# A decoder block on eight cores: chunk 0 of the weights moved whole between the halves of x, with K and V multiplied by halves

## The chip, the cores and the metric

The kernel runs on the 8 cores of one Trainium2 chip. Each core computes one block of 128 of the 1024 tokens, with the tokens before it that its window and its convolution need; no core talks to another. The metric is device time in microseconds of the slowest core: 243.99 us, the median of 3 runs (243.37 to 244.43).

## The reference

```python
h = rmsnorm(x, g_mix)
pu, pv, q, k, v, gate_a, gate_b = split(h @ w_in)          # 512, 512, 512, 128, 128, 1024, 1024
y_a = gelu(pu) * (W_s @ rmsnorm(gelu(pv)) + b_s)           # chunks of 128 positions, 4 groups, W_s lower triangular
y_b = sliding_window_attention(q, k, v, sinks, rel_bias)   # 8 heads, 2 kv heads, window 128, bias by bucket of distance
x = x + (sigmoid(gate_a) * (y_a @ w_pa) + sigmoid(gate_b) * (y_b @ w_pb)) @ w_out
up = causal_depthwise_conv(rmsnorm(x, g_ffn) @ w_up)       # width 3, 2 x 2816 channels
gate, val = split(up)
x = x + (silu(gate) * val) @ w_down
return rmsnorm(x, g_final)                                 # float32, d_model 1024
```

`rmsnorm(x)` scales every position by one number. The kernel therefore multiplies the weights with `h = x * g_mix` that is not yet normalised, and scales the products by that row of numbers (`r1`) when it reads them out.

## The kernel before

**Layout and tiling.** x stands transposed: 1024 features are 8 tiles (`k` = 0 to 7) of 128 partitions, and 258 positions (`EXT`) are the columns. It is loaded in two halves, `xt[:, 0:4]` and `xt[:, 4:8]` (`XPARTS = 2`, `XK = 4`), each with its own semaphore `s_x[i]`. All weights are one stream of units of 128 x 1024 float32 (512 KB); two units make a chunk, and chunk `c` goes to buffer `c % 8` of `raw`. The units come in this order: K, V (chunk 0), q (chunks 1 and 2), pv (chunks 3 and 4), pu (5 and 6), gates (from 7), mixers, w_out, then the FFN's. A unit of the plain kind is 8 matmuls (`tile`, L925), and each float32 matmul stands in the trace as two records. pv and the down projection are done as three products of split numbers instead (`product`, L899 to L901): ScalarE makes `w_hi` (L460), VectorE makes `w_lo` (L614), and PE waits for `s_lo`.

**Order.** The order on each queue is written out by hand, one program per engine. SyncE (L396 to L408) issues: first half of x, `rb` and `brow` (the bias table and its bucket rows), K's weights, second half of x, V's weights, chunks 1 and 2. Then it waits for `s_rrow` (the bias rows that VectorE copies out of PSUM), stores them to DRAM, and goes on with chunks 3 to 5, `wsT`, chunk 6, the load of `band` and chunk 7. From chunk 8 on, each load waits until PE has used the buffer.

**TensorE's opening.** 12 warm-up matmuls of ones (L943); the small products of the gMLP rows (L948, L950); `WARMUP2` = 9 more warm-ups (L952); K, tile by tile as VectorE makes `h` (`s_h`); the bias rows (L958), which need `brow_r`; V; then the sums of squares by a matmul with ones (L965, L967), which need `ssq1`; then the two q pairs, the transposes of v, and pv.

**VectorE's opening** (L632 to L660). `brow_r`, the copy of `brow` (L634); `nsink`; `h` tile by tile, 8 instructions (L640), each half behind its half of x; one `tensor_reduce` over all 8 tiles of `sq` into `ssq1` (L643); `rrow` (L645); `h_lo` (L649); `msr` and `ms1`; the row of `r1`; then K and V out of PSUM. ScalarE squares each half of x as it comes (L470), makes `h_hi`, and then `w_hi` for pv.

Of the kernel before, what the change touches and what calls it, by code (L numbers as in the profile page):

```python
# [121 lines left out]
def hybrid_block(nc, x, params, weights, g_sgu, w_s, b_s, rel_bias, bucket_rows, g_final, out):  # L122
    ctx = ExitStack()
    with ctx:
# [239 lines left out]
        def landed(eng, u):  # L364

            c = u // 2
            eng.wait_ge(s_raw[c % RAW], 16 * (c // RAW + (c % RAW > 0)))

# [16 lines left out]
        def _(sp):  # L385
# [9 lines left out]

            sp.dma_start(xt[:, 0:XK, :], x[:, 0:XK, :]).then_inc(s_x[0], 16)  # L396
            sp.dma_start(rb[0:NBUCKET, :], rel_bias).then_inc(s_rb, 16)
            sp.dma_start(brow[0:NBUCKET + 1, :], bucket_rows).then_inc(s_rb, 16)
            sp.dma_start(raw[:, 0, U_K, :], weights[0, :, U_K, :]).then_inc(s_kv[U_K], 16)
            sp.dma_start(xt[:, XK:KD, :], x[:, XK:KD, :]).then_inc(s_x[1], 16)  # L400
            sp.dma_start(raw[:, 0, U_V, :], weights[0, :, U_V, :]).then_inc(s_kv[U_V], 16)
            load(1)
            load(2)
            sp.wait_ge(s_rrow, 1)
            sp.dma_start(scratch.rearrange("(c e) h -> c (e h)", e=RB), rrow[0:NROW // RB, :]).then_inc(s_bout, 16)
            for c in range(3, 6):
                load(c)
# [201 lines left out]
        def _(dve):  # L609
            def lo(first, end):  # L610

                for i in range(first, end):
                    dve.wait_ge(s_hi, i + 1)
                    dve.tensor_tensor(w_lo[:, i % RING, :], raw_of(SPLIT[i]), w_hi[:, i % RING, :].bitcast(F32),  # L614
                                      ALU.subtract).then_inc(s_lo, 1)
# [19 lines left out]
            dve.wait_ge(s_par, 16)
            dve.tensor_scalar(nsink[:, :], par[:, C_SINK:C_SINK + NS], -1.0, None, ALU.mult)
            for k in range(KD):
                if k % XK == 0:
                    dve.wait_ge(s_x[k // XK], 16)
                dve.tensor_scalar(h[:, k, :], xt[:, k, :], par[:, C_GMIX + k:C_GMIX + k + 1], None,  # L640
                                  ALU.mult).then_inc(s_h, 1)
            dve.wait_ge(s_sq, XPARTS)
            dve.tensor_reduce(ssq1[:, :], sq[:, :, :].rearrange("p k n -> p n k"), AX_X, ALU.add).then_inc(s_ssq, 1)  # L643
            dve.wait_ge(s_bm, 1)
            dve.tensor_copy(rrow[0:NROW // RB, :], aux[0:NROW // RB, BIAS, 0:RB * NH]).then_inc(s_rrow, 1)  # L645
            for half in range(2):
# [249 lines left out]
        def _(pe):  # L896
# [54 lines left out]
            for _ in range(WARMUP2):  # L951
                pe.matmul(aux[:, VT, 0:P], ones[:, :], ones[:, :], start=True, stop=True)  # L952
            pe.wait_ge(s_kv[0], 16)
            tile(U_K, ps[:, slot("k"), 0:EXT], h, slice(0, EXT), ready=s_h).then_inc(s_unit, 1)
            pe.wait_ge(s_rb, 32)
# [4 lines left out]
            mm.then_inc(s_bm, 1)  # L960
            pe.wait_ge(s_kv[1], 16)
            tile(U_V, ps[:, slot("v"), 0:EXT], h, slice(0, EXT)).then_inc(s_unit, 1)
            pe.wait_ge(s_gmc, 1)
# [18 lines left out]
            for i in range(KA):  # L982
                pe.wait_ge(s_lo, i + 1)
                if i == 0:
                    pe.wait_ge(s_hlo, 2)
                for k2 in range(2):
                    k = 2 * i + k2
                    cols_w = slice(k2 * AW, (k2 + 1) * AW)
                    for b in range(2):
                        cols = slice(b * P, (b + 1) * P)  # L990
                        mm = product(ps[:, slot(f"pv{b}"), :], h_hi[:, k, cols], h_lo[:, k, cols],
                                     w_hi[:, i % RING, cols_w], w_lo[:, i % RING, cols_w], k == 0, k == KD - 1)
                mm.then_inc(s_unit, 1)
# [226 lines left out]
```

## Time and profile before

| | |
|---|---|
| median of 3 runs | 243.99 us (243.37 to 244.43) |
| the profiled execution's own time | 242.94 us |
| its span, core 1 (slowest) | 241.2 us |
| spans of cores 0 to 7 | 239.7, 241.2, 239.0, 240.8, 240.6, 239.7, 239.1, 241.2 us |
| busy in core 1 | PE 97%, VectorE 48%, ScalarE 35%, GpSimd 1% |
| moved by DMA | 62.63 MB, mean 260 GB/s |

The span of a core runs from its first to its last instruction; the execution's own time is 1.7 us above the longest span. Times in the rows are microseconds from the start of the core's span. The page is of core 1; other cores' rows are named as such.

### The profile page before, as it was taken

What the parts mean: (1) busy time and instruction counts of PE and PEld (TensorE: products, weight loads), DVE (VectorE), ACT (ScalarE), POOL (GpSimd) and SP (SyncE); (2) the same over time, 40 slices, a digit from 0 to 9 for tenths busy, and PEclk for the clock granted to TensorE, in tenths of its full rate; (3) what the DMA queues carried; (4) which work ended last, traced back from release to release, by engine and by line L of the source; (5) the groups of instructions that cost most, each with busy time, mean ns of one, the idle gap of its engine ahead of it and who ended that gap; (6) DMA issues with size and microseconds to landing.
All of it is one profiled execution on the core that took longest, in us unless ns stands there. A gap on an engine that the chain in (4) does not pass through costs nothing.

```text
span 241.2 us, 4249 instructions; the slowest of 8 cores (239.0 to 241.2 us)
## 1 busy us (share of the span) xinstructions
PE 233.0 (97%) x1700; PEld 213.3 (88%) x1700; DVE 116.4 (48%) x284; ACT 83.7 (35%) x181; POOL 3.6 (1%) x13
## 2 busy tenths in 40 slices
PE   8989999999999999999999999999999999999990
PEld 8769987998997999999999998989999898999980
DVE  0288830279910113322457567546754464654753
ACT  2240513323613130000105644624454343436542
POOL 1001010100000000000000000000000000000000
PEclk9999999999999999999999999999999999999997
DMA  6966999999998488789997686999889899860002
GB/s 178 313 228 194 325 308 303 357 338 323 360 330 323 162 245 292 246 259 213 308 344 293 224 312 221 331 287 307 293 319 319 262 322 302 308 240 0 1 0 90
DMA packets 9642, 62.63 MB, mean 260 GB/s; under 512 B 1256, under 2 KB 1549, under 8 KB 2454
## 3 DMA queue, kind: packets, MB, share of 16 engines
q1 hardware_dynamic: 9324, 62.07, 77.8%
q10 hardware_dynamic: 298, 0.27, 0.5%
q8 instruction: 14, 0.23, 0.4%
q14 instruction: 6, 0.05, 0.1%
HBM read 61.81 MB, written 0.54 MB: 258 GB/s over the span
## 4 chain that ended last, share of the span: by engine, by line
PE 92%; DMA 4%; DVE 1%; SPq 1%; ACT 0%; issue 0%; DVEq 0%
PE ps L925 70%; PE aux L899 4%; PE aux L901 4%; PE aux L900 4%; DMA xt<-in_x 4%; PE ps L901 2%; PE ps L899 2%; PE ps L900 2%; PE aux L1000 1%; PE aux L1019 1%; PE aux L1009 1%; PE ps L1033 1%; PE aux L958 0%; PE aux L1109 0%; ACT yt L599 0%; PE ps L1053 0%
## 5 line engine op out<-in xcount | busy, mean ns | idle before, releaser
L925 PEld LDWEIGHTS ps<-h2r,raw 128*128 128x128 f32 x640 | 75.3, 190 | 3.5
L925 PE MATMUL ps<-h2r,raw 128*128 128x130 f32 x640 | 78.2, 278 | 0.0
L925 PE MATMUL ps<-h,raw 128*128 128x130 f32 (+1 forms) x480 | 63.0, 286 | 1.6 <-DVE h L640 1.6
L925 PEld LDWEIGHTS ps<-h,raw 128*128 128x128 f32 x480 | 58.0, 190 | 5.5 <-DVE h L640 2.0
L614 DVE TENSOR_TENSOR w_lo<-raw,w_hi 128x1024 fp32r<-128x1024 f32 x26 | 31.6, 1224 | 38.8 <-ACT w_hi L460 38.7
L460 ACT ACTIVATE w_hi<-raw 128x1024 fp32r<-128x1024 f32 x26 | 27.0, 1052 | 10.8 <-DMA raw<-in_weights 10.8
L828 DVE SCALAR_TENSOR_TENSOR conv<-ps,par,conv 128x128 f32<-128x128 f32 x80 | 22.4, 342 | 0.0
L576 ACT ACTIVATE conv<-conv 128x128 f32<-128x128 f32 x22 | 6.8, 310 | 44.7 <-DVE conv L828 44.7
L899 PE MATMUL aux<-w_hi,f_lo 128*128 128x512 f32 x44 | 18.1, 412 | 0.0
L900 PE MATMUL aux<-w_lo,f_hi 128*128 128x512 f32 x44 | 17.3, 394 | 0.0
L901 PE MATMUL aux<-w_hi,f_hi 128*128 128x512 f32 x44 | 17.3, 394 | 0.0
L570 ACT ACTIVATE conv<-ps,par 128x128 f32<-128x128 f32 x40 | 15.9, 447 | 2.2 <-PE ps L925 2.0
L925 PE MATMUL ps<-mrg,raw 128*128 128x130 f32 x128 | 15.7, 279 | 0.0
L925 PEld LDWEIGHTS ps<-mrg,raw 128*128 128x128 f32 x128 | 14.9, 190 | 0.8 <-issue 0.2
L712 DVE TENSOR_TENSOR gate<-ps,r 128x260 f32<-128x260 f32 x8 | 3.4, 424 | 19.0 <-PE ps L925 19.0
L553 ACT ACTIVATE sq<-xn 128x260 f32<-128x260 f32 x4 | 1.7, 420 | 27.9 <-DVE xn L781 27.9
L901 PEld LDWEIGHTS aux<-w_hi,f_hi 128*128 128x128 f32 x44 | 8.2, 187 | 2.0
L900 PEld LDWEIGHTS aux<-w_lo,f_hi 128*128 128x128 f32 x44 | 8.3, 188 | 1.6
L899 PEld LDWEIGHTS aux<-w_hi,f_lo 128*128 128x128 f32 x44 | 8.3, 188 | 1.6
L925 PE MATMUL ps<-yt,raw 128*128 128x130 f32 x64 | 8.1, 279 | 0.0
L925 PE MATMUL ps<-yb,raw 128*128 128x130 f32 x64 | 8.1, 279 | 0.0
L925 PEld LDWEIGHTS ps<-yt,raw 128*128 128x128 f32 x64 | 7.5, 190 | 0.4
(147 smaller groups left out, 188.7 us busy)
## 6 DMA issues: line engine op xcount, KB each, us to landing
raw<-in_weights SPq DMA_DIRECT2D x55, 1024.0 KB, 8.0
xt<-in_x SPq DMA_DIRECT2D x2, 516.0 KB, 7.3
raw<-in_weights SPq DMA_DIRECT2D x2, 512.0 KB, 8.9
band<-band_rows SPq DMA_DIRECT2D x1, 1024.0 KB
gfin<-in_g_final SPq DMA_DIRECT2D x1, 512.0 KB, 9.3
out_dram<-outbuf SPq DMA_DIRECT2D x1, 352.0 KB, 2.9
wsT<-in_w_s SPq DMA_DIRECT2D x1, 256.0 KB, 13.3
out_dram<-outbuf ACTq DMA_DIRECT2D x1, 160.0 KB, 2.7
```

The source lines that it names most:

```text
L460: act.activation(w_hi[:, i % RING, :], raw_of(SPLIT[i]), ACT.Copy).then_inc(s_hi, 1)
L570: act.activation(conv[:, p % NC_BUF, e, :], up_of(p)[:, e, HALO:TOK], ACT.Identity, scale=par[:, w + 2:w + 3], bias=par[:, w + 3:w + 4]).t ...
L576: act.activation(t, t, ACT.Silu).then_inc(s_si, 1)
L614: dve.tensor_tensor(w_lo[:, i % RING, :], raw_of(SPLIT[i]), w_hi[:, i % RING, :].bitcast(F32), ALU.subtract).then_inc(s_lo, 1)
L712: dve.tensor_tensor(dst, pair_of(job), over2(r1[:, P:EXT]), ALU.mult).then_inc(done, 1)
L828: op = dve.scalar_tensor_tensor(out=c, in0=up_of(p)[:, e, tap:tap + P], scalar=par[:, w:w + 1], in1=c, op0=ALU.mult, op1=ALU.add)
L899: pe.matmul(dst, s_lo_ap, m_hi_ap, start=first, stop=False)
L900: pe.matmul(dst, s_hi_ap, m_lo_ap, start=False, stop=False)
L901: return pe.matmul(dst, s_hi_ap, m_hi_ap, start=False, stop=last)
L925: mm = pe.matmul(dst, w_tile(u, at0 + k), acts[:, k, cols], start=k == 0, stop=k == kn - 1)
L1000: mm = pe.matmul(aux[:, 2 * g + h // 2, (h % 2) * 2 * P:(h % 2 + 1) * 2 * P], q_sb[rows, h, HALO:TOK], k_sb[rows, 0:2 * P], start=True, st ...
L1009: mm = pe.transpose(aux[:, 2 * g + b, h * P:(h + 1) * P], sc[:, g, h, b * P:(b + 1) * P], ident[:, :])
```

## The change

Chunk 0 (K and V together) is loaded by one transfer of 1024 KB between the two halves of x, and `rb` and `brow` come behind the second half of x. Chunk 3 is issued ahead of the wait for `s_rrow`. PE waits for all of chunk 0, multiplies K's and then V's tiles 0 to 3, and then K's and V's tiles 4 to 7; the bias rows are multiplied behind V. VectorE folds the squares half by half and adds the two, and copies `brow` behind `h`, and `rrow` behind `h_lo`. The first unit of pv is made, and waited for, in two column halves. There is one warm-up matmul more.

```diff
-WARMUP2 = 9
+WARMUP2 = 10
@@ landed
-            eng.wait_ge(s_raw[c % RAW], 16 * (c // RAW + (c % RAW > 0)))
+            eng.wait_ge(s_raw[c % RAW], 16 * (c // RAW + 1))
@@ SyncE
             sp.dma_start(xt[:, 0:XK, :], x[:, 0:XK, :]).then_inc(s_x[0], 16)
+            load(0)
+            sp.dma_start(xt[:, XK:KD, :], x[:, XK:KD, :]).then_inc(s_x[1], 16)
             sp.dma_start(rb[0:NBUCKET, :], rel_bias).then_inc(s_rb, 16)
             sp.dma_start(brow[0:NBUCKET + 1, :], bucket_rows).then_inc(s_rb, 16)
-            sp.dma_start(raw[:, 0, U_K, :], weights[0, :, U_K, :]).then_inc(s_kv[U_K], 16)
-            sp.dma_start(xt[:, XK:KD, :], x[:, XK:KD, :]).then_inc(s_x[1], 16)
-            sp.dma_start(raw[:, 0, U_V, :], weights[0, :, U_V, :]).then_inc(s_kv[U_V], 16)
             load(1)
             load(2)
+            load(3)
             sp.wait_ge(s_rrow, 1)
             sp.dma_start(scratch...).then_inc(s_bout, 16)
-            for c in range(3, 6):
+            for c in range(4, 6):
                 load(c)
@@ ScalarE, hi
+                    if i == 0:
+                        act.activation(w_hi[:, 0, 0:AW], raw_of(SPLIT[0])[:, 0:AW], ACT.Copy).then_inc(s_hi_half, 1)
+                        act.activation(w_hi[:, 0, AW:D], raw_of(SPLIT[0])[:, AW:D], ACT.Copy).then_inc(s_hi, 1)
+                        continue
@@ VectorE, lo (the same by halves, s_lo_half and s_lo), and the opening
+            dve.wait_ge(s_par, 16)
+            dve.tensor_scalar(nsink...)
+            def gain_x(i):
+                dve.wait_ge(s_x[i], 16)
+                for k in range(i * XK, (i + 1) * XK):
+                    dve.tensor_scalar(h[:, k, :], xt[:, k, :], par[...], None, ALU.mult).then_inc(s_h, 1)
+            def fold_x(i, dst):
+                dve.wait_ge(s_sq, i + 1)
+                dve.tensor_reduce(dst, sq[:, i * XK:(i + 1) * XK, :].rearrange("p k n -> p n k"), AX_X,
+                                  ALU.add).then_inc(s_part, 1)
+            gain_x(0)
+            fold_x(0, ssq1[:, :])
+            gain_x(1)
             dve.wait_ge(s_rb, 32)
             dve.tensor_copy(brow_r[0:NBUCKET + 1, ::-1], brow[0:NBUCKET + 1, :]).then_inc(s_br, 1)
-            (nsink, h for k in 0..7, one tensor_reduce of sq, rrow)
+            fold_x(1, msr[:, :])
+            dve.wait_ge(s_part, 2)
+            dve.tensor_tensor(ssq1[:, :], ssq1[:, :], msr[:, :], ALU.add).then_inc(s_ssq, 1)
             (h_lo, two halves)
+            dve.wait_ge(s_bm, 1)
+            dve.tensor_copy(rrow...).then_inc(s_rrow, 1)
@@ TensorE
-            pe.wait_ge(s_kv[0], 16)
-            tile(U_K, ps[:, slot("k"), 0:EXT], h, slice(0, EXT), ready=s_h).then_inc(s_unit, 1)
+            landed(pe, U_K)
+            for part in range(XPARTS):
+                for u, job in ((U_K, "k"), (U_V, "v")):
+                    for k in range(part * XK, (part + 1) * XK):
+                        if u == U_K:
+                            pe.wait_ge(s_h, k + 1)
+                        mm = pe.matmul(ps[:, slot(job), 0:EXT], w_tile(u, k), h[:, k, :], start=k == 0, stop=k == KD - 1)
+                    if part == XPARTS - 1:
+                        mm.then_inc(s_unit, 1)
             pe.wait_ge(s_rb, 32)
             pe.wait_ge(s_br, 1)
             (bias rows)
-            pe.wait_ge(s_kv[1], 16)
-            tile(U_V, ps[:, slot("v"), 0:EXT], h, slice(0, EXT)).then_inc(s_unit, 1)
@@ TensorE, pv
-                pe.wait_ge(s_lo, i + 1)
-                if i == 0:
+                if i:
+                    pe.wait_ge(s_lo, i + 1)
+                else:
                     pe.wait_ge(s_hlo, 2)
                 for k2 in range(2):
+                    if i == 0:
+                        pe.wait_ge(*((s_lo, 1) if k2 else (s_lo_half, 1)))
```

## Rows read from the trace of the kernel before

**Rows 1.** The page, part 1: busy time, share of the span, instructions.

```profile
PE 233.0 (97%) x1700; PEld 213.3 (88%) x1700; DVE 116.4 (48%) x284; ACT 83.7 (35%) x181; POOL 3.6 (1%) x13
```

**Rows 2.** Timeline of core 1, opening: start us, us, engine, line, op, tiles, count.

```profile
5.90 0.35 DVE L634 COPY u_t<-brow 33x384 f32<-33x384 f32 x1 [4.98 <-DMA brow<-in_bucket_rows]
...
7.61 2.27 PE L952 MATMUL aux<-ones 128*128 128x128 f32 x18
...
9.72 1.91 PE L925 MATMUL ps<-h,raw 128*128 128x258 f32 x8
...
12.80 1.15 DVE L640 TENSOR_SCALAR h<-xt,par 128x258 f32<-128x258 f32 x4 [5.42 <-DMA xt<-in_x]
...
13.21 2.01 PE L925 MATMUL ps<-h,raw 128*128 128x258 f32 x8 [1.58 <-DVE h L640]
...
13.90 3.90 DVE L643 TENSOR_REDUCE ssq<-sq 128x258 f32<-128x2064 f32 x1
...
17.82 2.34 DVE L649 TENSOR_TENSOR h_lo<-h,h_hi 128x1024 fp32r<-128x1024 f32 x2
...
20.68 7.88 PE L925 MATMUL ps<-h,raw 128*128 128x130 f32 x64
```

**Rows 3.** Chain that ended last, core 1, in order of time: start, us, what.

```profile
15.22 1.14 PE aux L958 x6
16.36 3.69 PE ps L925 x16
20.05 0.43 PE aux L965 x2
20.48 0.34 PE aux L967 x4
```

**Rows 4.** Timeline of core 0: second half of x, K without a gap, q pairs.

```profile
9.91 3.65 PE L925 MATMUL ps<-h,raw 128*128 128x258 f32 x16
...
10.06 1.15 DVE L640 TENSOR_SCALAR h<-xt,par 128x258 f32<-128x258 f32 x4 [2.29 <-DMA xt<-in_x]
...
19.02 7.88 PE L925 MATMUL ps<-h,raw 128*128 128x130 f32 x64
```

**Rows 5.** Timeline of core 7: second half of x, q pairs, first two w_lo of pv.

```profile
12.59 1.15 DVE L640 TENSOR_SCALAR h<-xt,par 128x258 f32<-128x258 f32 x4 [3.75 <-DMA xt<-in_x]
...
20.47 7.88 PE L925 MATMUL ps<-h,raw 128*128 128x130 f32 x64
...
27.14 2.36 DVE L614 TENSOR_TENSOR w_lo<-raw,w_hi 128x1024 fp32r<-128x1024 f32 x2 [1.09 <-ACT w_hi L460]
```

**Rows 6.** Core 1 by stretches: us, busy of PE, PEld, DVE, ACT, POOL, PEclk, DMA share, GB/s.

```profile
0.00:12.80 12.80, 10.58 (x55) 9.51 (x55) 1.54 (x7) 3.17 (x6) 0.96 (x9) 1.00 0.84 253
4.00:12.00 8.00, 7.63 (x43) 6.55 (x42) 1.48 (x6) 1.68 (x4) 0.00 (x0) 1.00 1.00 302
12.00:14.00 2.00, 0.79 (x4) 0.70 (x5) 1.20 (x5) 1.20 (x2) 0.00 (x0) 1.00 1.05 377
18.00:20.00 2.00, 2.00 (x11) 1.74 (x10) 2.00 (x2) 0.00 (x0) 0.00 (x0) 1.00 0.28 34
```

**Rows 7.** Issues of core 1: SyncE's issue of V at 3.09, its time to landing.

```profile
3.09 0.43 SPq L401 DMA_DIRECT2D raw<-in_weights  x1
...
raw<-in_weights SPq DMA_DIRECT2D x1, 512.0 KB, 10.9
```

**Rows 8.** The same of core 7.

```profile
3.09 0.91 SPq L401 DMA_DIRECT2D raw<-in_weights  x1
...
raw<-in_weights SPq DMA_DIRECT2D x1, 512.0 KB, 12.8
```

**Rows 9.** Timeline of core 1: VectorE's first use of the band.

```profile
50.22 0.74 DVE L732 TENSOR_SCALAR band<-band,par 128x1024 f32<-128x1024 f32 x1
```

**Rows 10.** Core 1: TensorE's last matmul, and stretches behind it (columns as in rows 6).

```profile
235.31 0.39 PE L901 MATMUL aux<-w_hi,f_hi 128*128 128x512 f32 x1
...
236.00:237.00 1.00, 0.00 (x0) 0.00 (x0) 0.54 (x2) 0.43 (x2) 0.30 (x1) 1.00 0.06 16
...
239.00:240.00 1.00, 0.00 (x0) 0.00 (x0) 0.00 (x0) 0.00 (x0) 0.00 (x0) 0.50 1.01 388
```

More of the change, by code:

```diff
@@ L243, in hybrid_block @@
         s_lo = sem("unit_lo_made")
+        s_hi_half = sem("first_unit_half_hi_made")
+        s_lo_half = sem("first_unit_half_lo_made")
         s_unit = sem("unit_multiplied")
@@ L267, in hybrid_block @@
         s_ssq = sem("x_squares_added")
+        s_part = sem("x_squares_folded")
         s_sum = sem("x_squares_summed")
@@ L612, in lo @@
                 for i in range(first, end):
+                    if i == 0:
+                        dve.wait_ge(s_hi_half, 1)
+                        dve.tensor_tensor(w_lo[:, 0, 0:AW], raw_of(SPLIT[0])[:, 0:AW], w_hi[:, 0, 0:AW].bitcast(F32),
+                                          ALU.subtract).then_inc(s_lo_half, 1)
+                        dve.wait_ge(s_hi, 1)
+                        dve.tensor_tensor(w_lo[:, 0, AW:D], raw_of(SPLIT[0])[:, AW:D], w_hi[:, 0, AW:D].bitcast(F32),
+                                          ALU.subtract).then_inc(s_lo, 1)
+                        continue
                     dve.wait_ge(s_hi, i + 1)
@@ L632, in _ @@
             dve.memset(one[:, :], 1.0).then_inc(s_one, 1)
+            dve.wait_ge(s_par, 16)
+            dve.tensor_scalar(nsink[:, :], par[:, C_SINK:C_SINK + NS], -1.0, None, ALU.mult)
+            def gain_x(i):
+                dve.wait_ge(s_x[i], 16)
+                for k in range(i * XK, (i + 1) * XK):
+                    dve.tensor_scalar(h[:, k, :], xt[:, k, :], par[:, C_GMIX + k:C_GMIX + k + 1], None,
+                                      ALU.mult).then_inc(s_h, 1)
+            def fold_x(i, dst):
[5 more added lines that the diff above has]
+            gain_x(1)
             dve.wait_ge(s_rb, 32)
             dve.tensor_copy(brow_r[0:NBUCKET + 1, ::-1], brow[0:NBUCKET + 1, :]).then_inc(s_br, 1)
[L635 to L645, printed above, removed]
+            fold_x(1, msr[:, :])
+            dve.wait_ge(s_part, 2)
+            dve.tensor_tensor(ssq1[:, :], ssq1[:, :], msr[:, :], ALU.add).then_inc(s_ssq, 1)
             for half in range(2):
@@ L650, in _ @@
                                   ALU.subtract).then_inc(s_hlo, 1)
+            dve.wait_ge(s_bm, 1)
+            dve.tensor_copy(rrow[0:NROW // RB, :], aux[0:NROW // RB, BIAS, 0:RB * NH]).then_inc(s_rrow, 1)
             dve.wait_ge(s_sum, 1)
@@ L982, in _ @@
             for i in range(KA):
-                pe.wait_ge(s_lo, i + 1)
-                if i == 0:
+                if i:
+                    pe.wait_ge(s_lo, i + 1)
+                else:
                     pe.wait_ge(s_hlo, 2)
                 for k2 in range(2):
+                    if i == 0:
+                        pe.wait_ge(*((s_lo, 1) if k2 else (s_lo_half, 1)))
                     k = 2 * i + k2
```

1 line of the change is left out of this document (removed).

## The prediction

> **What bounds the kernel now.** The page comes first: PE is busy for 97% of core 1's span [rows 1], so a change pays only where TensorE waits. The timelines of several cores, set beside their spans, say when it stops waiting. Core 1 starts its first q pair at 20.68 us [rows 2], core 0 at 19.02 [rows 4], core 7 at 20.47 [rows 5]; their spans in the table are 241.2, 239.7 and 241.2, so that 220.5, 220.7 and 220.7 us are left behind that start. Early or late, a core takes the same from there. The time is **the start of the q pairs on the slowest core, plus 220.6**, and the change can act only ahead of it, unless it makes a new wait behind it.
>
> Now the timeline and the chain up to there, on core 1. K's tiles 0 to 3 run at 9.72, straight behind the warm-ups. The second half of x lands at 12.80 (VectorE's idle of 5.42 us ends with it), and PE resumes at 13.21 with tiles 4 to 7, after 1.58 us of idle [rows 2]. From there it has no gap: 2.01 for the half of K, 1.14 for the bias rows, 3.69 for V, 0.43 and 0.34 for the sums of squares [rows 2, 3]. From landing to q pairs that is 20.68 - 12.80 = 7.88 us. On core 0 the second half of x is there at 10.06, K's 16 records run in one piece of 3.65 us, and TensorE doesn't wait [rows 4]. What makes a core slow is a late second half of x: 12.80 on core 1, 12.59 on core 7 [rows 5].
>
> **The opening after the change, as a sum.** PE's first real matmul now waits for all of chunk 0. Call its landing C, and that of the second half of x T. Behind C stand parts 0 of K and V (8 tiles) and parts 1 (8 tiles), twice the 3.69 us of V now, the bias rows 1.14 and the sums 0.77 [rows 3]: 9.29, and about 0.1 for the release, my guess, as a landing with one instruction of VectorE between costs 0.41 [rows 2]. The q pairs start no earlier than **C + 9.4**. Behind T stand VectorE's first tile 0.41, the half of K 2.01, the half of V 1.85, bias rows and sums 1.91: no earlier than **T + 6.2**. The later of the two counts.
>
> If T alone bound, the change would save 7.88 - 6.2 = 1.7 us at the same landing, as V's first half is no longer behind it. But K's first half is no longer ahead of C: those 1.91 us at 9.72 ran while the second half of x was on its way, and now wait for V's weights too. In the queue chunk 0 ends nearly where the second half of x ends now: 516 + 1024 = 1540 KB up to its end, where 516 + 1 + 49.5 + 512 + 516 = 1594.5 KB stood. With C = 12.80 the q pairs would start at 22.2, 1.5 us later than 20.68.
>
> **How much earlier than 12.80 is C?** Two gains, both from rates. The 54.5 KB less take 0.15 us at 377 GB/s. And K and the second half of x, 1.05 MB in rows of 4 KB, moved between 4 and 12 us, at 302 GB/s, where the stretch from 12 to 14, mostly of chunks with rows of 8 KB, had 377 [rows 6]: 3.5 us at the one, 2.8 at the other, 0.7 less. How much of that is the size of the rows and how much the start of the run, no row tells. I take both, 0.85 us, so C = 11.95. The bounds are wide: nothing gained (12.80) at one end, and at the other a landing at 10.06 as on core 0 [rows 4], 2.7 us earlier.
>
> A caution stands in the rows. By 12.80 core 1 had moved 12.80 x 253 GB/s = 3.2 MB [rows 6], twice what stands in the queue up to the end of x. The other half belonged to V and the chunks behind. So the landing is not bytes over rate; a few lagging DMA engines set it. The Trainium skill ("DMA: Bandwidth & Descriptors", the section on why a DMA increments its semaphore by 16) has the mechanism: a DMA runs on up to 16 engines that finish independently, and only the full 16 mean landed. The trace agrees, with V landed at 3.09 + 10.9 = 14.0, only 1.2 us behind x [rows 7]. By that rule one transfer of 1 MB ahead of PE's first matmul waits for the slowest engine over twice the bytes of K, and if the lag follows the bytes nothing of the 0.85 is gained: the sum would be rival A's.
>
> **T.** It moves to where V ends now, with 516 + 1024 + 516 KB ahead of its end: 14.0 on core 1 [rows 7], 15.9 on core 7 (3.09 + 12.8 [rows 8]). On core 1 T + 6.2 = 20.2, below C + 9.4 = 21.35. On core 7 it is 22.1 with nothing gained and 21.2 with the 0.85, beside 12.59 - 0.85 + 9.4 = 21.1 from C. T binds there at most by a hair.
>
> **The other edits.** Each has its cover, and I cost them at nothing.
> - The fold by halves: `ssq1` is ready at 13.90 + 3.90 = 17.8, and PE comes for it at 20.05 [rows 2, 3], so nothing waits for it now. After the change VectorE needs behind T 1.15 for `h`, 0.35 for `brow`, half of 3.90 for the second fold and some 0.4 for the add (its tile of `h` takes 1.15 / 4 = 0.3): T + 3.9, where PE arrives at T + 5.4. Without that cover the loss is the difference. The first fold lies in VectorE's idle of 5.42 us.
> - `brow` behind x: VectorE is through with its copy at T + 1.5, PE asks at T + 4.3. The transfer has till then.
> - `rrow` behind `h_lo`: `h_lo` takes 2.34 [rows 2], so it ends near T + 6.3, and the wait for the bias rows of PE ends at T + 5.4. SyncE, behind its wait for `rrow`, stores it and issues chunks 4 and 5, `wsT`, chunk 6 and the band near 21 instead of 18. Chunk 3 leaves ahead of that wait now, and can move at 18 to 20 us, where the queue had 34 GB/s [rows 6]; so chunks 3 and 4 are there no later than before. The band is first touched at 50.22 [rows 9], with over 20 us of cover. `msr` stands behind `rrow` on VectorE and comes at most 0.3 us late; PE meets its chain again behind 7.88 us of q pairs.
> - pv's first unit by halves: PE gets there on core 7 at 20.47 + 7.88 = 28.35, and the first `w_lo` is done at 27.14 + 1.2 = 28.3 [rows 5]: no wait, but by nothing. An earlier q would meet chunk 3 there as the next wait. With chunk 3 issued early it is gone, and the halves have nothing left to shorten; their price is one more fixed cost on two idle engines.
> - One more warm-up is 2.27 / 9 = 0.25 us [rows 2], inside PE's wait for C.
>
> Net on the slowest core: 9.4 - 7.88 = +1.5, less 0.85: **+0.65 us**. The profiled execution of 242.94 would be 243.6. It stood 1.05 below the median of the runs, so I forecast 243.99 + 0.65 = **244.6 us**.
>
> **The rivals.**
> - *A, the landing is no earlier* (slower). Chunk 0 lands on the slowest core where the second half of x did; q starts at 22.2, +1.5, 245.5 us. It makes the kernel slower by what can be told when less than 0.3 of the 0.85 is gained. For it: the engines that lag on core 1, and the 15.9 of core 7, by which T + 6.2 alone would give 22.1. Against it: fewer bytes and longer rows ahead of C.
> - *B, chunk 0 lands early everywhere* (faster). If the lag comes with the number of rows and the two small transfers, it goes with them: C = 10.06 as on core 0 gives q at 19.5, and T of 14.0 less 0.85 gives 19.4. That is -1.2, 242.8 us; it is faster than now from C = 11.3 on. Against it: two cores whose same place in the queue landed after 12.5.
> - *C, the clock.* The warm-ups end at 9.9, with one more at 10.1, so PE idles 1.9 to 2.7 us ahead of C. The granted clock stayed 1.00 through the 1.58 us of idle now [rows 2, 6]. 0.50, the level of 1.2 GHz, stands at 239 to 240 us, behind the last matmul at 235.31; at 236 to 237 it was still 1.00 [rows 10]. If it fell here, parts 0 would take 3.7 us more: 248.3 us. The Trainium skill ("TensorE: Matmul & The Clock Gate", Part 1) states that an idle TensorE is gated to 1.2 GHz; the end of this trace agrees, and by it the sum is this rival's.
> - *D, a new wait behind the q pairs*, from transfers 3 us late: the distance from q to the end grows by about 1 us. Against it stand the 20 us of cover.
>
> **Chances.** A measurement of this kernel can tell about 0.5%, 1.2 us, from no change. The forecast, within that, 0.60; A 0.22; B 0.13; C 0.04; D 0.01. Faster is B, 0.13; slower is A, C and D, 0.27. The range, 242.8 to 246.2, reaches from B's time to A's with 0.7 more for a tail like core 7's; some 0.15 is left outside.
>
> **What would show it.** Right: on the slowest cores the first L925 starts 1.5 to 3 us behind the warm-ups, released by chunk 0; its 32 records of K and V run to the bias rows with hardly a gap for `h`; q starts near 21.3, and 220.6 us follow. The fold and `rrow` release nothing on PE. Wrong: a gap of PE inside K and V (T binds); q below 20.5 on all cores (B); a granted clock below 1.00 there (C); or a distance from q to the end other than 220.6, which would mean that the change acts where I saw nothing.

## The result, and the profile after

The changed kernel takes **247.04 us**, the median of 7 runs (244.88 to 251.03), beside 244.26 us for the kernel before in the same series (7 runs, 243.37 to 245.7). The ratio is 1.0105, with an interval of 1.0062 to 1.0147: slower by about 1%, and outside the range of 242.8 to 246.2. Ratios here leave out executions near 265 or 279 us, in which some cores stood at a granted clock near 0.81 for 160 us or more, except where every execution of a kernel was one.

The profiled execution took 247.04 us too, with these spans:

```profile
core 0: 241.0 us, clock 0.995
core 1: 240.5 us, clock 0.999
core 2: 245.1 us, clock 0.976
core 3: 245.3 us, clock 0.978
core 4: 240.9 us, clock 0.993
core 5: 243.3 us, clock 0.988
core 6: 240.8 us, clock 0.993
core 7: 244.0 us, clock 0.989
```

Cores 0, 1, 4 and 6 stay below the 241.2 us of the slowest core before; the other four are late and show a lower clock. Core 7 is the plain case. Its opening, from the timeline (start, duration, engine, line, tiles, count, idle time and what ended it):

```profile
1.22 0.42 SPq L395 DMA_DIRECT2D raw<-in_weights  x1
...
1.62 0.38 ACTq L471 DMA_DIRECT2D par<-in_params  x1
1.69 0.43 SPq L400 DMA_DIRECT2D xt<-in_x  x1
...
7.65 2.50 PE L978 MATMUL aux<-ones 128*128 128x128 f32 x20
...
11.95 0.17 DVE L648 TENSOR_SCALAR nsink<-par 128x10 f32<-128x10 f32 x1 [11.03 <-DMA par<-in_params]
12.03 1.14 DVE L654 TENSOR_SCALAR h<-xt,par 128x258 f32<-128x258 f32 x4
...
12.53 8.89 PE L985 MATMUL ps<-h,raw 128*128 128x258 f32 x32 [2.38 <-DVE h L654]
...
18.31 0.43 DVE L670 TENSOR_TENSOR ssq<-ssq,msr 128x258 f32<-128x258 f32 x1
...
22.49 0.70 PE L996 MATMUL aux<-ssq,ones 128*128 128x258 f32 x2
...
23.39 0.80 PE L951 MATMUL ps<-h,raw 128*128 128x130 f32 x5
```

and the transfers of the opening with their time from issue to landing:

```profile
raw<-in_weights SPq DMA_DIRECT2D x1, 1024.0 KB, 8.7
xt<-in_x SPq DMA_DIRECT2D x1, 516.0 KB, 11.1
par<-in_params ACTq DMA_DIRECT2D x1, 102.0 KB, 10.3
```

Chunk 0 is there at 1.22 + 8.7 = 9.9 us, two microseconds earlier than forecast and before the warm-ups end. What PE waits for is `h`, and VectorE waits for `par`, the params with `g_mix`, which land at 11.9. Core 7 of the kernel before, timeline and transfers (the answer to [rows 5]):

```profile
7.63 0.16 DVE L636 TENSOR_SCALAR nsink<-par 128x10 f32<-128x10 f32 x1
7.71 1.13 DVE L640 TENSOR_SCALAR h<-xt,par 128x258 f32<-128x258 f32 x4
...
par<-in_params ACTq DMA_DIRECT2D x1, 102.0 KB, 5.5
```

The same transfer, issued at the same time, took 5.5 us there and takes 10.3 now. On all cores it was 3.9 to 5.5 and is 8.5 to 10.3. It is issued by ScalarE, 0.4 us behind chunk 0's issue by SyncE; before, only the first half of x and the 1 KB of `rb` were issued ahead of it.

The second part of the loss is the clock. Stretches of core 7 and of core 3 (columns as in [rows 6]; PEclk is the third from the end):

```profile
12.00:15.00 3.00, 2.48 (x8) 2.12 (x9) 3.00 (x7) 2.01 (x2) 0.00 (x0) 0.76 0.97 295
15.00:18.00 3.00, 3.00 (x11) 2.39 (x11) 3.00 (x7) 1.06 (x1) 0.00 (x0) 0.67 0.93 325
```

```profile
12.00:15.00 3.00, 3.00 (x8) 2.35 (x9) 3.00 (x6) 2.00 (x2) 0.00 (x0) 0.50 0.91 295
...
20.00:24.00 4.00, 4.00 (x23) 3.45 (x23) 1.03 (x5) 0.46 (x2) 0.27 (x1) 0.81 0.06 17
24.00:32.00 8.00, 8.00 (x59) 7.79 (x59) 6.64 (x11) 3.95 (x5) 0.44 (x1) 0.81 0.92 272
```

On cores 3, 5 and 7, where PE idled 2.60, 2.14 and 2.38 us ahead of its first real matmul, the clock fell to 0.50, the level of 1.2 GHz, for a part of K and V: their 32 records take 8.9 us. On cores 0, 1, 4 and 6, with 1.30 to 1.59 us of idle, it stayed 1.00 and they take 7.21. The Trainium skill ("TensorE: Matmul & The Clock Gate", Part 1) states that an idle TensorE is gated to the lower clock; these two groups of cores agree. The length of the idle time does not settle it alone: when this kernel was traced once more, one core kept 1.00 behind an idle of 2.14 us and took 7.21 (below). Core 2 is a third case: its clock was 0.50 from 9 to 12 us, in the warm-ups, which took 3.98 us instead of 2.50, behind 1.03 us of idle and the small gMLP products. Its K and V took 7.33.

So the time went like this. **Core 7:** q pairs at 23.39, where the slowest core had 20.68 [rows 2]: +2.7. Of it 12.53 + 9.2 = 21.7 is the late `h` (+1.0), and 8.89 - 7.21 = 1.7 the clock. Behind q stand 244.0 - 23.39 = 220.6 us, as before. **Core 3**, the slowest: q at 22.90 (+2.2), and 245.3 - 22.90 = 222.4 behind it (+1.8), with the clock at 0.81 between 20 and 35 us. Together that is 4.1 us by the spans, 245.3 - 241.2, as 247.04 - 242.94 is. **Core 2** lost most of its time in this way: q at 21.46, and 223.6 behind it, with a mean clock of 0.70 to 0.73 between 20 and 32 us.

The same two cores set the time of the whole series. In all seven executions the slowest core is 2 or 3, with a span of 243.1 to 249.3 us and a mean clock of 0.955 to 0.986. The longest span of the other six cores is 242.2 to 244.0, with a median of 242.5; with the 1.7 us that an execution takes beyond its longest span that is 244.2, the time of the kernel before. So the late `h` and the fall to 0.50 make single cores late, and most of the 1% is a lower clock on cores 2 and 3. How much of that is 0.50 and how much 0.81 only the one trace shows, and why it is these two cores no run shows.

### The profile page after: what moved, and what is told of

Read it like the earlier page. It is cut to its first block, busy times and chain, and to the rows that moved or that the text cites. A ratio compares the mean times of both kernels' runs of the same rounds, so it can differ in the third digit from the quotient of the medians.

```text
span 245.3 us, 4256 instructions; the slowest of 8 cores (240.5 to 245.3 us)
## 1 busy us (share of the span) xinstructions
PE 235.9 (96%) x1702; PEld 216.0 (88%) x1702; DVE 116.8 (48%) x287; ACT 83.6 (34%) x182; POOL 4.6 (2%) x13
## 4 chain that ended last, share of the span: by engine, by line
PE 93%; DMA 4%; DVE 1%; ACTq 0%; ACT 0%; issue 0%; DVEq 0%
PE ps L951 67%; PE aux L925 4%; PE aux L927 4%; PE aux L926 4%; DMA par<-in_params 4%; PE ps L985 4%; PE ps L925 2%; PE ps L927 2%; PE ps L926 2%; PE aux L1034 1%; PE aux L1053 1%; PE aux L1043 1%; PE ps L1067 1%; PE aux L991 0%; PE aux L1143 0%; PE aux L996 0%
## 5 line engine op out<-in xcount | busy, mean ns | idle before, releaser
L951 PE MATMUL ps<-h,raw 128*128 128x130 f32 x448 | 56.6, 284 | 0.0
L951 PEld LDWEIGHTS ps<-h,raw 128*128 128x128 f32 x448 | 53.5, 195 | 2.7 <-issue 1.0
L628 DVE TENSOR_TENSOR w_lo<-raw,w_hi 128x1024 fp32r<-128x1024 f32 x25 | 30.4, 1224 | 38.2 <-ACT w_hi L466 38.2
L466 ACT ACTIVATE w_hi<-raw 128x1024 fp32r<-128x1024 f32 x25 | 26.1, 1051 | 10.4 <-DMA raw<-in_weights 10.4
L576 ACT ACTIVATE conv<-ps,par 128x128 f32<-128x128 f32 x40 | 15.9, 446 | 1.8 <-PE ps L951 1.8
L985 PE MATMUL ps<-h,raw 128*128 128x258 f32 x32 | 8.9, 444 | 2.6 <-DVE h L654 2.6
L985 PEld LDWEIGHTS ps<-h,raw 128*128 128x128 f32 x32 | 7.1, 226 | 4.1 <-issue 2.8
```

The lines of the kernel that those rows point to most:

```text
L576: act.activation(conv[:, p % NC_BUF, e, :], up_of(p)[:, e, HALO:TOK], ACT.Identity, scale=par[:, w + 2:w + 3], bias=par[:, w + 3:w + 4]).t ...
L951: mm = pe.matmul(dst, w_tile(u, at0 + k), acts[:, k, cols], start=k == 0, stop=k == kn - 1)
L985: mm = pe.matmul(ps[:, slot(job), 0:EXT], w_tile(u, k), h[:, k, :], start=k == 0, stop=k == KD - 1)
```

## The experiments

**The small rows first.** The changed kernel with one difference: `rb` and `brow` are issued ahead of chunk 0.

```diff
             sp.dma_start(xt[:, 0:XK, :], x[:, 0:XK, :]).then_inc(s_x[0], 16)
-            load(0)
-            sp.dma_start(xt[:, XK:KD, :], x[:, XK:KD, :]).then_inc(s_x[1], 16)
             sp.dma_start(rb...), sp.dma_start(brow...)
+            load(0)
+            sp.dma_start(xt[:, XK:KD, :], x[:, XK:KD, :]).then_inc(s_x[1], 16)
```

> The changed kernel, but rb and brow are issued ahead of chunk 0 again, so that chunk 0 leaves SyncE at about 2.2 us, behind ScalarE's issue of the params at 1.63 (it left at 1.22 in the changed kernel, ahead of it). Theory P (the params wait for what is issued ahead of them, and h, and so TensorE, for the params): the params land about 4.5 us after their issue as before (8.5 to 10.3 in the changed kernel), TensorE's first L985 starts right behind the warm-ups or at chunk 0's landing (9 to 10 us) instead of 10.7 to 12.5, no core's granted clock falls ahead of 20 us, the q pairs start at 18.5 to 19.8 us on all cores, and the time is 242 to 243.5, ratio to the kernel before 0.990 to 0.998. Rival L (chunk 0's own landing is the bound, and was only masked): L985 still starts after 11 us, ratio 1.00 to 1.01. Rival S (rows of 8 KB on the rings delay the params, in whatever order): params still over 8 us from issue, ratio about 1.01.

Core 5, the slowest of its cores, timeline and the params' landing:

```profile
1.62 0.38 ACTq L471 DMA_DIRECT2D par<-in_params  x1
...
2.21 0.36 SPq L395 DMA_DIRECT2D raw<-in_weights  x1
...
5.90 1.14 DVE L654 TENSOR_SCALAR h<-xt,par 128x258 f32<-128x258 f32 x4
...
10.91 7.24 PE L985 MATMUL ps<-h,raw 128*128 128x258 f32 x32 [0.70 <-DMA raw<-in_weights]
...
20.13 3.98 PE L951 MATMUL ps<-h,raw 128*128 128x130 f32 x32
...
par<-in_params ACTq DMA_DIRECT2D x1, 102.0 KB, 4.2
```

Chunk 0 is now issued at 2.21, behind the params. They land in 3.9 to 5.5 us, and `h` starts at 5.6 to 7.3. PE's first real matmul waits for chunk 0 on six of the eight cores, as the prediction had it, and follows the warm-ups at once on the other two. The clock stays 1.00, and q starts at 18.95 to 20.13. Median 242.88, ratio to before 0.9988 (0.9965 to 1.0011), a little above what I expected; three of 11 executions were near 266. In the other eight no core's span passed 242.3 us, so the lower clock of cores 2 and 3 is gone too. The place of two small transfers accounts for the loss, late `h` and lower clock together, and the rest of the change as a whole moves nothing that can be measured in these executions.

**Params issued by SyncE, ahead of everything.**

```diff
+            sp.dma_start(par[:, :], params).then_inc(s_par, 16)
             sp.dma_start(xt[:, 0:XK, :], x[:, 0:XK, :]).then_inc(s_x[0], 16)
...
-            act.dma_start(par[:, :], params).then_inc(s_par, 16)
```

> The changed kernel, but SyncE issues the params, ahead of the first half of x, instead of ScalarE behind the two gMLP rows. Theory P: params land within 4.5 us of their issue at 0.8, all else some 0.4 us later than in e1; q pairs start at 18.7 to 20 us, clock 1.00 up to there, ratio 0.990 to 1.000. Rival L: as for e1, L985 after 11 us. Rival S: params late even at the head of the queue, ratio about 1.01.

Landed 2.0 to 2.7 us after issue; q at 19.16 to 20.35; median 244.67, ratio 1.0014 (0.9969 to 1.0059); two of 11 near 266. Five of the other nine took 242.5 to 242.9; in the other four, at 244.7 to 246.5, one or two cores had a mean clock of 0.983 to 0.988, for a reason that no trace shows. The late q goes here too, with `rb` and `brow` left behind x, so it was the params and not the bias rows.

**More warm-ups.** The late params stay; only the idle time of PE goes.

```diff
-WARMUP2 = 10
+WARMUP2 = 18
```

> The changed kernel with WARMUP2 = 18 in place of 10: 2 us more of warm-ups fill most of TensorE's idle ahead of L985. By theory P with the clock as the second part of the loss: params still land 8.5 to 10.3 us after their issue, L985 starts as late as in the changed kernel (10.7 to 12.5) or at the end of the warm-ups, but the granted clock stays 1.00 and the 32 records take 7.2 us on every core (8.9 on three cores of the changed kernel). So the slowest core gains 1.7 us: 244.5 to 245.5 us, ratio 1.000 to 1.006. If the clock is no part of the loss, the ratio stays about 1.010. If the clock is all of it, the ratio is about that of e1.

Core 7, timeline:

```profile
7.75 4.29 PE L978 MATMUL aux<-ones 128*128 128x128 f32 x36
11.20 0.17 DVE L648 TENSOR_SCALAR nsink<-par 128x10 f32<-128x10 f32 x1 [10.27 <-DMA par<-in_params]
...
11.88 7.14 PE L985 MATMUL ps<-h,raw 128*128 128x258 f32 x32
```

K and V take 7.14 to 7.21 us on every core, though the params land 8.9 to 10.1 us after their issue. This separates the two parts on six cores: without the idle time there is no fall of the clock in K and V, and the late `h`, with warm-ups that end close to it, leaves q at 20.62 to 21.54. On cores 2 and 6 the clock fell earlier, to 0.50 to 0.57 between 8 and 11 us. There the 36 records of the warm-ups took 5.91 us and ended well behind `h`, and q started at 22.60 and 22.74. The two executions outside 267 took 244.48 and 245.31, ratio 1.0069 (0.9996 to 1.0142); six of 8 were near 267.

**Order, or the size of the rows?** Chunk 0's transfer has rows of 8 KB, twice those of K. The kernel before, with `rb` and `brow` behind V: K follows the first half of x at once, all in rows of 4 KB.

```diff
             sp.dma_start(xt[:, 0:XK, :], ...)
-            sp.dma_start(rb...), sp.dma_start(brow...)
             sp.dma_start(raw[:, 0, U_K, :], ...), sp.dma_start(xt[:, XK:KD, :], ...), sp.dma_start(raw[:, 0, U_V, :], ...)
+            sp.dma_start(rb...), sp.dma_start(brow...)
```

> The kernel before with rb and brow issued behind V instead of ahead of K, so that K's 512 KB leave SyncE at 1.22 us, ahead of the params, with all rows still 4 KB. Theory P: the params land later than the 4.4 us of before, by about half of what chunk 0 cost them: 6 to 7.5 us after the issue, and about the time that K lands. Rival S (it is the rows of 8 KB): they stay at 4 to 5 us. The time of a single run says little; h starts at 7.7 to 9, inside TensorE's warm-ups, so the q pairs start as before, 18.5 to 20.7 us.

Core 3, timeline and params:

```profile
13.30 0.35 DVE L634 COPY u_t<-brow 33x384 f32<-33x384 f32 x1 [12.38 <-DMA brow<-in_bucket_rows]
...
14.13 5.69 PE L925 MATMUL ps<-h,raw 128*128 128x258 f32 x16 [5.24 <-DVE h L640]
...
par<-in_params ACTq DMA_DIRECT2D x1, 102.0 KB, 7.8
```

Params 7.3 to 8.5 us after issue, with no row over 4 KB ahead of them: the order is enough. That is above the expected 6 to 7.5. The time, 251.28 in one execution, I had not foreseen: VectorE's copy of `brow` stands ahead of `h` in this kernel, so `h` came at 13.65 to 16.35 and q at 25.28 to 28.84. The reorder of VectorE in the change protects against just that.

**Bias rows in PE's wait for chunk 0.** The first experiment's kernel, with `brow` copied first, the three bias matmuls ahead of PE's wait for chunk 0 and `rrow` behind the first fold.

```diff
+            dve.wait_ge(s_rb, 32); dve.tensor_copy(brow_r...)       # ahead of nsink and h
...
             for _ in range(WARMUP2): ...
+            pe.wait_ge(s_rb, 32); pe.wait_ge(s_br, 1); (bias rows)
             landed(pe, U_K)
```

> e1 (rb and brow ahead of chunk 0), with brow copied first on VectorE, the bias rows multiplied ahead of TensorE's wait for chunk 0 (in its idle there) and rrow copied behind the first fold; WARMUP2 = 9. Theory: in e1 the q pairs start 9.2 us behind TensorE's first L985, which waits for chunk 0, and 1.14 us of these are the bias rows. With them in the wait it is 8.1 us: q pairs at 17.8 to 19.0 us, spans 238.5 to 239.8, ratio 0.991 to 0.996, the first version below the kernel before beyond doubt. Rival: the second half of x takes over as the bound (q no earlier than its landing plus 5.1): with landings of 12.4 to 13.8 that is 17.5 to 18.9, so it can take back 0.3 us at most. Rival: the bank read or the earlier stores disturb something behind; then the 220.6 us from q to the end would grow.

q starts at 18.42 to 18.80 as expected, and the four undisturbed cores have spans of 239.1 to 239.4. But cores 2 to 5 were granted 0.81 from 17 or 18 us on for some 160 us and took 262; all 7 executions were near 264 (264.33, ratio 1.0901, 1.087 to 1.0931). The opening is the best so far, and the time the worst.

**Fold and first pv unit whole**, in the first experiment's kernel.

```diff
-            fold_x(0, ssq1[:, :]), fold_x(1, msr[:, :]), (their sum)
+            dve.wait_ge(s_sq, XPARTS)
+            dve.tensor_reduce(ssq1[:, :], sq[:, :, :].rearrange("p k n -> p n k"), AX_X, ALU.add).then_inc(s_ssq, 1)
...  (w_hi, w_lo and the first pv unit as in the kernel before)
```

> e1 with the squares folded whole again (one reduce of 3.9 us behind h and brow) and pv's first unit made whole again. My prediction costed both at nothing. Then: q pairs start 9.2 us behind the first L985 as in e1 (19 to 20.1 us), no wait of TensorE for ssq1 or for w_lo, ratio as e1's 0.999 within 0.002. Rival: the fold is needed after all; ssq1 is then ready 5.4 us behind the landing of x, at 17.8 to 19.2, where TensorE asks for it 8.4 us behind its first L985, at 18.1 to 19.3: a wait of 0.1 to 0.5 us on single cores, and 0.2% at most.

Core 4, timeline:

```profile
10.24 3.75 PE L966 MATMUL ps<-h,raw 128*128 128x258 f32 x16 [1.32 <-DMA raw<-in_weights]
...
14.15 3.75 PE L966 MATMUL ps<-h,raw 128*128 128x258 f32 x16 [0.15 <-DVE h L642]
...
15.07 3.87 DVE L651 TENSOR_REDUCE ssq<-sq 128x258 f32<-128x2064 f32 x1
17.84 1.21 PE L972 MATMUL aux<-rb,u_t 33*128 33x8 f32 x6
...
19.08 0.67 PE L977 MATMUL aux<-ssq,ones 128*128 128x258 f32 x2
```

The reduce ends at 18.94 and PE's sums follow at 19.08, 0.1 late. Core 6 has the same 0.1, the other cores none. From first matmul to q it is 9.2 on cores 0, 1 and 5, as with halves. On core 4 it is 9.7, but 0.4 of that is the second half of x, which landed at 13.74 and held up `h` (the gap in the rows). Cores 2, 3, 6 and 7 take 9.4 to 9.7, and their clock was at 0.81 from about 18 us on. So the fold by halves buys 0.1 us, on two cores. Its executions, all 5 near 265, allow no comparison of times.

**K whole, then V whole**, in the first experiment's kernel.

```diff
             landed(pe, U_K)
-            for part in range(XPARTS): (K's half, V's half)
+            tile(U_K, ..., ready=s_h).then_inc(s_unit, 1)
+            tile(U_V, ...).then_inc(s_unit, 1)
```

> e1 with K whole and then V whole on TensorE, instead of both by halves. The forecast's sum: behind the second half of x then stand 0.41 + 2.01 + 3.69 + 1.14 + 0.77 = 8.0 us. With landings of 12.4 to 13.8 the q pairs start at 20.4 to 21.8, 0.5 to 1.7 us later than in e1, with a gap of TensorE between K's tiles 3 and 4; ratio to the kernel before 1.002 to 1.006. Rival: chunk 0 binds even then (its landing plus 9.3), and nothing changes, ratio 0.999.

Core 0, timeline:

```profile
10.61 2.01 PE L951 MATMUL ps<-h,raw 128*128 128x258 f32 x8 [1.00 <-DMA raw<-in_weights]
...
13.49 5.50 PE L951 MATMUL ps<-h,raw 128*128 128x258 f32 x24 [0.87 <-DVE h L654]
```

The gap inside K is back on seven cores, 0.53 to 0.96 us long, q at 19.98 to 20.96, median 243.93, ratio 1.0063 (1.0035 to 1.0091) to the kernel before. With chunk 0 whole, the halves are worth 0.8 to 1.0 us (q of the first experiment, 18.95 to 20.13, beside these).

**Chunk 3 behind the wait for `rrow`**, in the first experiment's kernel.

```diff
             load(2)
-            load(3)
             sp.wait_ge(s_rrow, 1)
```

> e1 with chunk 3 issued behind the wait for rrow again. rrow is copied near 18.5 to 19.5 us, chunk 3 is issued at about 19 to 20 and lands 6.5 us or so later, at 25.5 to 26.5; w_hi and w_lo of the first half of pv's first unit then are ready some 1.4 us later, about 27 to 28, where TensorE comes at 27 to 28. Theory: a wait of 0 to 1 us for w_lo on some cores ahead of the first pv product, so that 220.6 us from q to the end become up to 221.6; the early issue of chunk 3 is what covers that. Rival: nothing waits, and the early issue was worth nothing.

Core 6, timeline:

```profile
27.59 0.63 ACT L462 ACTIVATE w_hi<-raw 128x512 fp32r<-128x512 f32 x1 [6.83 <-DMA raw<-in_weights]
...
29.09 0.47 PE L924 MATMUL ps<-w_hi,h_lo 128*128 128x512 f32 x1 [1.17 <-DVE w_lo L620]
```

Chunk 3 lands at 27.6, `w_lo` comes late, and PE idles 1.17 us ahead of pv: 222.3 us behind q. On cores 0 and 5 it is 221.5 and 221.4, elsewhere 220.5 to 220.9. The early issue of chunk 3 is what keeps the 220.6 with an early q. Its one execution took 243.69 us.

**The changed kernel and the first experiment's again**, on the chip of the last four, to see whether the 0.81 belongs to them there. No edit.

> The changed kernel once more, unedited, so that it stands on the same chip as f2. Theory P: params land 8.5 to 10.3 us after their issue, first L985 at 10.7 to 12.5, a granted clock of 0.50 for 3.4 us on the cores whose idle ahead of it passes 2 us, slowest q at 22.5 to 23.5, ratio to the kernel before 1.006 to 1.015. If it comes out at 1.00 here, the loss belonged to the chip of the first run.

> e1 once more (the changed kernel with rb and brow ahead of chunk 0), beside f1 on one chip. Theory P: params 4 to 5.5 us after issue, first L985 at 9.6 to 10.9, slowest q at 19.8 to 20.3, ratio 0.997 to 1.001, and so about 1% below f1. What is also open is how often a pair of cores falls to a granted clock of 0.81 for most of the run, which cost 22 us in e5 and e6: it was seen with K and V in one stretch of 7.24 us that starts within 0.4 us on both cores of a pair. If that stretch alone brings it, most executions here are near 265 us.

The changed kernel: seven of 8 executions near 266 and one of 244.81, beside a median of 242.88 of the kernel before; the params again late (8.6 to 9.6). Core 4 and the clock behind its idle time:

```profile
11.87 7.21 PE L985 MATMUL ps<-h,raw 128*128 128x258 f32 x32 [2.14 <-DVE h L654]
```

Here 2.14 us of idle left the clock at 1.00, as 1.94 did on core 1, and 2.54 on core 6 did not (0.50, and 8.76 us for K and V). The other kernel: 5 of 5 near 265, params at 4.0 to 6.4 and q at 19.09 to 20.05. So a ratio of these two can't be given on this chip. The kernel before had none of 11 in the earlier series on this chip, and of 22 in this one none near 265 and two near 279, in which cores 4 to 7 showed a mean clock of 0.815 to 0.906. Cores 2 and 3 of the second kernel took 263.2 and 262.8 us, at a mean clock of 0.88. Core 3 by stretches:

```profile
15.00:20.00 5.00, 5.00 (x26) 4.29 (x25) 4.22 (x6) 0.76 (x1) 0.00 (x0) 0.89 0.94 337
...
100.00:150.00 50.00, 50.00 (x353) 48.34 (x352) 18.21 (x54) 6.81 (x16) 0.00 (x0) 0.81 0.76 239
150.00:200.00 50.00, 50.00 (x352) 47.17 (x351) 26.17 (x66) 22.11 (x49) 0.00 (x0) 0.90 0.82 262
```

**Two kernels with a pause between the halves.** Both are the first experiment's with `brow` copied first and the bias matmuls between parts 0 and parts 1 of K and V. One keeps chunk 0 whole; the other also loads K and V by two transfers ahead of the second half of x.

```diff
             for part in range(XPARTS): (K's half, V's half)
+                if part == 0:
+                    pe.wait_ge(s_rb, 32); pe.wait_ge(s_br, 1); (bias rows)
-            pe.wait_ge(s_rb, 32); pe.wait_ge(s_br, 1); (bias rows)
# the second kernel alone:
-            load(0)
+            sp.dma_start(raw[:, 0, U_K, :], ...), sp.dma_start(raw[:, 0, U_V, :], ...)
```

> e1 with brow copied first and the bias rows multiplied between the halves; chunk 0 stays whole. Chunk 0's landing plus 9.3 us is as in e1, the second half of x's landing plus 4.9 instead of 6.2. As chunk 0 binds in e1 on nearly all cores: q at 19 to 20.2, ratio 0.997 to 1.000, as e1. It tells f3's two edits apart: what f3 gains over this is the split of chunk 0's transfer. And where e5 (no break between the halves of K and V, bias rows ahead) ran at a granted clock of 0.81, this one has the break: if the break is what matters, it runs at 1.00 nearly always.

> e1 with K and V loaded by transfers and semaphores of their own again, both ahead of the second half of x, brow copied first, and the bias rows multiplied between the halves (K and V tiles 0 to 3, bias rows, K and V tiles 4 to 7). TensorE then starts at K's landing, 8.7 to 10.1 us, behind or inside the warm-ups, has 3.75 + 1.14 us of work until the second half of x (12 to 13.8), and behind that only 0.41 + 3.75 + 0.77, 4.9 us. q pairs at 17.5 to 19.2 us, 1.0 to 1.5 us earlier on the slowest core than in the kernel before, ratio 0.992 to 0.996. Rival: V's landing, behind K's, leaves a hole and x is late enough that the start is 19.5 and the ratio 0.999. Second rival: both cores of a pair start together and their granted clock falls to 0.81 as in e5; then about 264 us. The bias rows, 1.14 us of matmuls with 8 columns, stand as a break in the stretch of K and V here, as in the kernel before.

Chunk 0 whole: q at 18.90 to 20.54, median 242.31, ratio 0.9996 (0.9973 to 1.0018), none of 10 near 265. Two transfers: the second half of x lands at 12.4 to 15.8, PE stops for V's weights and for `h`, q at 18.88 to 20.61, ratio 1.0036 (1.0008 to 1.0064) where I expected 0.992 to 0.996, one of 12 at 278.5.

**Without the change's order: bias rows inside K.** The kernel before, with the bias matmuls between K's tiles 3 and 4, where PE waits for the second half of x [rows 2], and chunk 3 issued early.

```diff
+            load(3)
             sp.wait_ge(s_rrow, 1)
...
+            for k in range(KD):
+                pe.wait_ge(s_h, k + 1); mm = pe.matmul(... w_tile(U_K, k) ...)
+                if k == XK - 1: (waits for s_rb and s_br, bias rows)
```

> The kernel before with two edits: the bias rows are multiplied between K's tiles 3 and 4, where TensorE waits for the second half of x, and chunk 3 is issued ahead of the wait for rrow. Queue order, whole K then whole V, fold and pv's unit are those of before. Theory from the sums that held so far: behind the second half of x then stand 0.41 + 2.01 + 3.75 + 0.77 = 6.9 us instead of 7.9, and behind TensorE's start of K at 9 to 10 us 9.2 as before. q at 18.2 to 19.9, 0.8 to 1.0 us earlier on the slowest core, ratio 0.995 to 0.998. Rival: V's landing, at 13.2 to 15.9, is met by V 1.1 us earlier than now, and takes half of the gain back on one core. A clock of 0.81: not expected, as the stretch has its break.

Core 2, its slowest, timeline:

```profile
9.78 1.91 PE L957 MATMUL ps<-h,raw 128*128 128x258 f32 x8
...
11.62 1.21 PE L962 MATMUL aux<-rb,u_t 33*128 33x8 f32 x6
...
14.61 3.65 PE L926 MATMUL ps<-h,raw 128*128 128x258 f32 x16
...
18.89 7.88 PE L926 MATMUL ps<-h,raw 128*128 128x130 f32 x64
```

K, bias rows, K and V in one piece; q at 17.86 to 18.89, spans of 238.5 to 239.6, **median 241.86, ratio 0.9949 (0.9925 to 0.9973)**. It beats both kernels, by 1.2 us against the one before. Two of 12 executions were near 265. That the gain is the 1.14 us of bias rows, moved into idle time, is argued and not shown: in this trace the second half of x landed early, at 10.2 to 11.5, and PE would have waited for it 0.6 us at most without the bias rows. Nor does a run tell apart the bias rows and the early chunk 3 that came with them.

**How long must the pause be?** The kernel with bias rows between the halves, with two of the three bias matmuls ahead of chunk 0 and one between the halves (0.38 us), with one and two (0.76), and with all three ahead (none, the fifth experiment's kernel again). Warm-ups are 9.

```diff
+            bias_rows(0, 2)          # (0, 1) in the second, (0, RB) in the third
             landed(pe, U_K)
...
-                    (all bias rows between the halves)
+                    bias_rows(2, RB).then_inc(s_bm, 1)          # (1, RB); none in the third
```

> f4 with two of the three bias rows' matmuls ahead of the wait for chunk 0 and one between the halves of K and V: a break of 0.38 us instead of 1.14 in the stretch of K and V. If any break keeps the granted clock at 1.00: q at 18.4 to 19.5 us (chunk 0's landing plus 8.5), 0.7 earlier than f4, 241.5 us, ratio 0.992 to 0.996. If the break has to be long: granted clock 0.81 on one or more pairs of cores in most executions, 264 us, as in e5.

> As g2 with one matmul ahead and two between the halves: a break of 0.76 us. If a break of this length is enough where 0.38 is not, this is the better kernel: q at 18.7 to 19.8, ratio 0.994 to 0.998. If both are enough it is 0.1 to 0.2% above g2; if neither is, near 264 us.

> e5 once more, on the chip of g2 and g3, as their control with no break at all. With a granted clock of 0.81 on one or more pairs: near 264 us. If it runs at 242 here, this chip doesn't fall to 0.81 and g2 and g3 say nothing on the break.

With 0.38 us, q at 18.59 to 19.76, 7 of 12 executions near 264, the others at ratio 0.9993 (0.9958 to 1.0027). With 0.76, q at 18.63 to 19.68, 4 of 10, the others 0.9985 (0.9938 to 1.0031). With none, 3 of 4; the fourth took 246.29, and on its core 7 warm-ups and part of K and V ran at 0.50. On this one chip, by pause between the halves of K and V:

| pause | executions near 265 us |
|---|---|
| none (six series of kernels) | 27 of 30 |
| 0.38 us | 7 of 12 |
| 0.76 us | 4 of 10 |
| 1.14 us | 0 of 10, and 0 of 12 with K and V apart (one at 278.5) |
| idle of 0.5 to 1.0 us inside K, then V (seventh experiment) | 0 of 4 |
| kernel before | 3 of 62 (two more near 279) |
| kernel before, bias rows inside K | 2 of 12 |

In the changed kernel's order, less pause came with more of them; the last row has the full pause and some all the same. On the other chip the first experiment's kernel had fewer (3 of 11 where this one had 5 of 5), and the one with 18 warm-ups had 6 of 8. What in the pauseless stretch brings it is open: the bias matmuls between the halves change the load, the sums and the timing at once.

## Why the prediction was wrong

- **The bound and its form held.** 220.5 to 220.7 us stand behind the start of the q pairs on six of the eight cores, and on the others the clock was at 0.81. From PE's first real matmul to q it was to be 9.29 and is 9.2: K and V 7.15 instead of 7.38, bias rows 1.14, sums 0.90 instead of 0.77.
- **C, the landing of chunk 0, was missed by two microseconds.** Forecast 11.95; measured 8.4 to 9.9. My 0.85 of gain was taken from average rates; the bound of 10.06 was closer. T was 14.0 to 15.9 in the forecast and is 11.8 to 13.3; it binds nowhere here, as forecast. With the params early it binds on single cores, with gaps of 0.15 to 0.61 us inside K and V.
- **The step that failed:** "PE's first real matmul now waits for all of chunk 0". It waits for `h`, and `h` for the params, which landed at 10.1 to 11.9, 1.0 to 2.2 us behind chunk 0. The sum priced the move of chunk 0 past `rb` and `brow`, both on SyncE's queue, and the moved transfers' own landings; the params' transfer, on ScalarE's queue, entered it nowhere. Every term of VectorE's opening began at T, and its beginning, `nsink` behind `par`, was taken to be where it was. With their issue ahead of chunk 0's again, the params give the forecast's shape, with chunk 0 at 9.7 to 10.9. The 242.88 us are rival B's time, but not its gain of 1.2 us: the kernel before took 243.5 in that series.
- **Rival C was right in kind, at a chance of 0.04 and with a price too high.** The clock fell where PE idled 2.1 to 2.6 us, in a wait for `h` and not for chunk 0, and cost 1.7 us and not 3.7, as only a part of parts 0 and parts 1 ran at 0.50. Its 1.9 to 2.7 us of idle time were in the prediction; against the 1.58 that [rows 2] show to be harmless they deserved more than 0.04.
- **Rival D did not come**. With the early q of the first experiment it is the early chunk 3 that keeps it away (1.2 us of idle on core 6 without it).
- **The edits costed at nothing** cost nothing: `ssq1` is ready at 18.74 on core 7, where PE comes at 22.49, and `brow` and `rrow` release nothing on PE. The fold by halves has a use that was not in the sum, of 0.1 us on two cores where `h` is early.
- **The lower clock behind q, on cores 2 and 3,** was foreseen by no case and stood at nothing in the sum. It carries 1.8 of the 4.1 us of the profiled execution. Without these two cores the series would lie near 244.2 us, inside the range. The first experiment undid it together with the late `h`, so it hangs on the step that failed; by what way is not shown.

## What to carry to other kernels

When a large transfer moves forward, list every transfer of every queue that is issued after its new place and ask who waits for each: a small one on another engine's queue is held up too (102 KB here, by 4.4 to 5.3 us). Then look at what the new wait does to TensorE's idle time, as an idle of 2.1 to 2.6 us cost 1.7 more in the matmuls behind it on three cores. Work that needs nothing late (here the bias rows) can go into the gap itself; the kernel with that, and with chunk 3 issued early, gave the 0.5% that the reordering of the big transfers did not.

## What the runs showed of the hardware

- **A transfer of another queue is held up by the one issued just before it.** The params, 102 KB, land 3.9 to 5.5 us after issue with 516 KB ahead (3.3 to 7.8 over the later kernels of that order); 8.5 to 10.3 with 1540 KB, of which the last 1024 were issued 0.4 us earlier; 7.3 to 8.5 with K's 512 KB there; 2.0 to 2.7 as the first of all. The Trainium skill ("DMA: Bandwidth & Descriptors", the section "Issuing engines are not separate DMA queues") states that transfers of all issuing engines run on the same 16 DMA engines and interleave. The runs agree that the queues share; a 102 KB transfer that lands 1.0 to 2.2 us behind the 1 MB issued ahead of it shows little interleaving.
- **A granted clock of 0.81 that comes and goes while PE stays busy.** It takes cores by pairs (2 and 3, 4 and 5, 6 and 7, and in one execution 0 and 1), starts near 17 to 20 us in the traces, holds for about 160 us in the executions near 265 and for 15 us on core 3 of the changed kernel, and ends while PE stays busy: 0.81 from 100 to 150 us, 1.00 behind 178. On cores so taken 22.5 to 23.0 us more stand behind q. The Trainium skill ("TensorE: Matmul & The Clock Gate", Part 1) states a peak-current limiter that takes a whole die to 13/16 of the clock once three of its cores run dense matmuls, and holds while the load lasts. The level agrees; here cores 0 and 1 stayed at 1.00 beside 2 and 3, and of 62 executions of the kernel before, on one chip and with eight busy cores, 57 had none that lasted.
